# The root of the head norms: square root and reciprocal in place of logarithm and exponential

### Which function is being tuned?

```python
def rms_norm(x, w):
    xf = x.astype(jnp.float32)
    y = xf * lax.rsqrt(jnp.mean(xf * xf, axis=-1, keepdims=True) + EPS)
    return (y * w.astype(jnp.float32)).astype(x.dtype)

def l2_normalize(x):
    xf = x.astype(jnp.float32)
    return xf * lax.rsqrt(jnp.sum(xf * xf, axis=-1, keepdims=True) + EPS)
...
q = rms_norm(q, sb_q_norm_w[l])
k = rms_norm(k, sb_k_norm_w[l])
...
gq = l2_normalize(gq)
gk = l2_normalize(gk)
```

### Which lines change?

The logarithm and the exponential with scale -0.5 on ScalarE become one square root on ScalarE, from PSUM into `rt`. VectorE takes the reciprocal of `rt` in place, ahead of its multiply. The PSUM bank is given back to TensorE by the square root. The semaphore `step` now orders VectorE's reciprocal before its multiply.

```diff
                             act.wait_ge(ss_full, n + 1)
                             if n >= 8:
                                 act.wait_ge(scaled, n - 7)
-                            nc.scalar.activation(rt[:, n % 8, :], pa[:, n % 4, :], ACT.Ln, scale=1.0 / count,
-                                                 bias=eps[:, 0:1]).then_inc(step, 1)
-                        for n in group:
-                            act.wait_ge(step, n + 1)
-                            nc.scalar.activation(rt[:, n % 8, :], rt[:, n % 8, :], ACT.Exp, scale=-0.5
-                                                 ).then_inc(root_ready, 1)
+                            nc.scalar.activation(rt[:, n % 8, :], pa[:, n % 4, :], ACT.Sqrt, scale=1.0 / count,
+                                                 bias=eps[:, 0:1]).then_inc(root_ready, 1)
...
                         if n >= 4:
-                            pe.wait_ge(step, n - 3)
+                            pe.wait_ge(root_ready, n - 3)
...
                         dve.wait_ge(root_ready, n + 1)
+                        nc.vector.reciprocal(rt[:, n % 8, :], rt[:, n % 8, :]).then_inc(step, 1)
+                        dve.wait_ge(step, n + 1)
                         gain = columns_of(n)
```

### Where does the old version spend its time?

One profiled execution on the slowest core, in us unless ns is written; L12 is line 12 of the kernel. 1 busy time (PEld: TensorE's weight loads), 2 busy tenths in 40 slices (PEclk: granted clock), 3 DMA queues, 4 the chain that ended last, 5 costly groups with the idle time before them and its releaser, 6 DMA issues. The chain is left out here.

```text
span 3869.0 us, 32333 instructions
## 1 busy us (share of the span) xinstructions
PE 3022.9 (78%) x10884; PEld 1959.7 (51%) x10884; DVE 1879.2 (49%) x3542; ACT 937.4 (24%) x1761; POOL 1239.8 (32%) x1227
## 2 busy tenths in 40 slices
PE   6999979777869789577799986666756776686787
PEld 6886658533557378377778775222322322232232
DVE  5743542243342436344352436666567557654443
ACT  2122222533223834511133232111111111111111
POOL 0000000022100000133300003777767777676665
PEclk7999989956789889799999998888878888787788
DMA  6531223100122012000022324999999999999997
GB/s 215 194 132 44 89 64 98 44 2 1 44 87 76 1 34 98 5 1 0 0 66 98 109 104 174 350 367 356 376 359 357 374 375 376 360 364 385 373 354 308
DMA packets 227134, 697.80 MB, mean 180 GB/s; under 512 B 22068, under 2 KB 24372, under 8 KB 226615
## 3 DMA queue, kind: packets, MB, share of 16 engines
q0 software_dynamic: 147456, 536.94, 36.3%
q1 hardware_dynamic: 79560, 159.43, 12.2%
HBM read 690.00 MB, written 6.30 MB: 180 GB/s over the span
## 5 line engine op out<-in xcount | busy, mean ns | idle before, releaser
L2238 DVE CUSTOM_DVE_ANT_0 proj_banks<-u_rows,h 128x1024 f32<-128x1024 f32 x512 | 626.1, 1240 | 451.6 <-DMA u_rows<-in_peer_u_dram,eidx 376.7
L2219 POOL DMA_INDIRECT u_rows<-in_peer_u_dram,eidx x512 | 517.4, 1011 | 592.6 <-DVEq L2260 436.7
L2314 PE MATMUL work_banks<-v_rows,diag 128*128 128x512 f32 x1024 | 500.4, 643 | 221.5 <-issue 175.2
L218 DVE TENSOR_TENSOR weights_low<-weights_raw,weights_high 128x2048 fp32r<-128x2048 f32 x108 | 247.5, 2292 | 522.2 <-ACT weights_high L213 511.7
L2314 PEld LDWEIGHTS work_banks<-v_rows,diag 128*128 128x128 f32 x1024 | 207.8, 205 | 506.6 <-issue 506.1
L2314 PE MATMUL work_banks<-x_res,diag 128*128 128x512 f32 x512 | 294.5, 716 | 214.3 <-issue 146.8
L276 PE MATMUL proj_banks<-h_low,weights_high 128*128 128x512 f32 x896 | 355.8, 397 | 26.3 <-DVE weights_low L218 9.1
L213 ACT CAST weights_high<-weights_raw 128x2048 fp32r<-128x2048 f32 x108 | 206.0, 1908 | 653.8 <-PE proj_banks L276 631.4
L276 PE MATMUL proj_banks<-h_high,weights_low 128*128 128x512 f32 x896 | 353.5, 394 | 0.0
L276 PE MATMUL proj_banks<-h_high,weights_high 128*128 128x512 f32 x896 | 353.4, 394 | 0.0
L1239 POOL TENSOR_SCALAR fox_lg<-fox_lg,fox_sm 128x128 f32<-128x128 f32 (+1 forms) x64 | 68.3, 1084 | 784.0 <-DVE fox_sm L1219 784.0
(11 more groups left out here) (397 smaller groups left out, 4761.5 us busy)
## 6 DMA issues: line engine op xcount, KB each, us to landing
weights_raw<-in_w_in_dram SPq DMA_DIRECT2D x36, 1024.0 KB, 5.1
weights_raw<-in_ret_w_in_dram SPq DMA_DIRECT2D x24, 1024.0 KB, 5.2
ret_gate<-in_mod_w_dram SPq DMA_DIRECT2D x20, 1024.0 KB, 8.4
weights_raw<-in_fox_w_in_dram SPq DMA_DIRECT2D x16, 1024.0 KB, 5.6
weights_raw<-in_ret_w_out_dram SPq DMA_DIRECT2D x8, 1024.0 KB, 5.1
weights_raw<-in_peer_w_q_dram SPq DMA_DIRECT2D x8, 1024.0 KB, 5.1
u_rows<-in_peer_u_dram,eidx POOLq DMA_INDIRECT x512
ret_v<-in_mod_w_dram SPq DMA_DIRECT2D x4, 1024.0 KB, 13.6
```

What stands on the lines that cost most here:

```text
L218: nc.vector.tensor_tensor(wlo[h][:, :, :], raw[h][:, :, :], whi[h][:, :, :].bitcast(F32), ALU.subtract).then_inc(w_split[h], 1)
L2219: nc.gpsimd.indirect_dma_start(out=ur[:, s, e, :] if table is u_tab else v_row(s, e), out_offset=None, in_=table, in_offset=bass.IndirectO ...
L2238: nc.vector.tensor_tensor_reduce(out=trash[:, e % 2, :], in0=ur[:, g % 2, e, :], in1=h3[:, t, :], scale=1.0, scalar=0.0, op0=ALU.mult, op1 ...
L2314: last = nc.tensor.matmul(pa[:, 2 * (t % 2) + half, :], diag[:, s, e, :], v_row(s, e)[:, half * CW:(half + 1) * CW], start=(first and e == 0),
```

### How fast was the old version?

| | |
|---|---|
| time, median of 3 runs | 3867.6 us (3866.41 to 3871.01) |
| the profiled execution: time / span | 3870.8 us / 3869.0 us |
| TensorE busy | 3022.9 us (78%) |
| VectorE busy | 1879.2 us (49%) |
| ScalarE busy | 937.4 us (24%) |
| mean granted TensorE clock | 0.863 of full speed |
| 730.0 to 772.5 us (first call): TensorE, VectorE, ScalarE busy | 20.60, 10.60, 38.49 us |
| ScalarE table loads in the four calls | 24 of 1283 ns |

### What was expected?

VectorE was to bound the four phases at about 4.07 us per tile. Added 27.6, 25.8, 13.8 less 1.3, about 15 and 1.3 us make about 82, perhaps 2 more for the clock: 3951 us, range 3933 to 3967.

### What happened to the run time?

The kernel now needs 2.2% more time.

| | before | after |
|---|---|---|
| time, median of 8 runs | 3867.0 us (3863.0 to 3875.7) | 3951.5 us (3942.0 to 3957.8) |
| ratio to before | 1 | 1.0215 (95% interval 1.0200 to 1.0229) |
| profiled execution: time / span | 3870.8 / 3869.0 us | 3946.0 / 3943.9 us |
| TensorE, VectorE, ScalarE busy | 3022.9, 1879.2, 937.4 us | 3018.5, 2041.2, 891.2 us |
| mean granted TensorE clock | 0.863 | 0.855 |

The kernel became 84.5 us slower. VectorE is busy 162 us longer and ScalarE 46 us less.

A forecast was written before the change was run, and what follows sets the result against it.

The forecast's parts named there:

- The size of the reciprocal: VectorE's reciprocal over 512 columns per tile, carried on at 6.25 ns a column from narrower ones: about 3.35 us.
- VectorE as the bound: In the four phases between barriers VectorE needs about 4.07 us per tile; ScalarE and TensorE run ahead.
- The sum by phase: What the four phases add, with 1.3 us for a later table load: together about 82 us.
- Forgetting attention: First phase, 16 tiles: from 37.5 us to 65.1, counted from the end of the first root, adding 27.6.
- the stick-breaking q: Phase of 8 tiles: put at about 15 us added.
- the stick-breaking k: Phase of 8 tiles: from 18.8 us to 32.6, adding 13.8, less 1.3 for the first table load, now absent.
- the delta rule: Phase of 16 tiles, multiply 0.63 us: from 38.7 us to 64.5, adding 25.8.
- The small terms: Beyond the phases: 1.3 us for a table load and perhaps 2 for the TensorE clock.
- a table load that the next exponential needs: On ScalarE, in the phase that follows: 1.3 us added.
- a lower TensorE clock: TensorE's clock starts lower after the longer stretches: perhaps 2 us more.
- The rival: Wide reciprocals stream at 0.69 us, VectorE needs 1.4 us per tile, kernel near 3815 us; chance of faster 0.05.

### Why the prediction held

**The main cause.** The kernel became 84.5 us slower because VectorE's reciprocal over a 128 x 512 tile takes 3.35 us. In series with the multiply that makes 4.05 us per tile, and VectorE becomes the bound of the four head-norm phases, which stand between barriers and overlap with nothing else. They grew from 130.3 to 210.6 us. With the reciprocal alone replaced by an operation of 0.42 us on the same tile the kernel took 3812.5 us, which is 55.7 us faster than the kernel before (3868.2 us in those runs).

**The size of the reciprocal.** No reciprocal wider than 32 columns ran in the kernel before. The prediction carried the cost on in a straight line, 178 ns at 4 columns and 353 at 32, to 3.35 us at 512; it measured 3347 ns. This step carried the forecast. It went 16 times beyond the widest reciprocal seen, from two points; a third in the same trace lies on the line too, 203 ns at 8 columns, where 178 + 4 x 6.25 gives 203. The Trainium skill, on its page "VectorE: DVE Perf Modes" (section "First, the fixed hardware budget"), says that the reciprocal runs as an iterated division on a pipe that adds in one slice, one of its stages. The trace agrees as far as the cost goes, 3347 ns against 422 for a multiply and add on that tile; no run here shows how the division is done.

**VectorE as the bound.** The prediction had 4.07 us per tile, with ScalarE and TensorE running ahead; it is 4.05, and the square root now waits up to 3.36 us for VectorE to free a buffer. That a bound hides the other engine's savings was tested: with logarithm and exponential put back on ScalarE, but the reciprocal kept, the kernel took 3972.2 us, only 21 us more than with the square root. The first roots of the four phases, which come later there, account for 19.9 us of it.

**The sum by phase.** Forgetting attention was to add 27.6 us and added 27.5 (41.9 to 69.4); the stick-breaking q about 15, given without its working, and 14.6 (21.0 to 35.6); the stick-breaking k 12.5, and 13.0 (23.3 to 36.3); the delta rule 25.8, and 25.2 (44.1 to 69.3). The delta rule's 64.5 us after the change is 0.3 more than its own terms give: with a multiply of 0.63 in place of 0.69, a tile takes 4.01 us, and 16 take 64.2. Together that is 80.9 forecast and 80.3 measured.

**The small terms.** Beyond the phases the prediction allowed 1.3 us for a table load that the next exponential needs, and perhaps 2 for a lower TensorE clock. The load is there, 1283 ns ahead of the first exponential of the stick-breaking attention. The Trainium skill, on the page "ScalarE: Activation LUTs" (section "What ACT_TABLE_LOAD costs"), has the same 1283 ns and counts a drain of about 1380 ns beside it for each switch. Here this load begins 0.02 us behind the activation ahead of it and the next activation 0.01 us behind the load, so no drain shows.

The prediction counted one load that comes back. Six do: one ahead of the first exponential of the forgetting attention, one here, and four in the delta rule. The four head norms have 2 loads in place of 24, but the whole kernel has 59 in place of 75. Little of it reaches the end. The forgetting attention's first exponential starts 6.9 us behind its phase in place of 6.7, and the part with the delta rule's four didn't grow. In the kernel with the operation of 0.42 us in the reciprocal's place, which has the load ahead of the stick-breaking attention too, that attention took 102.9 us, against 102.65 before without it, at the same granted clock of 0.84 and 0.97 in its two parts.

The changed kernel's attention took 5.1 us more in its profiled execution, at 0.72 and 0.92. So the 5.1 us go with the clock and hardly with the load. What lowered the clock isn't settled: with logarithm and exponential put back TensorE idled for 25.3 us ahead of the attention, in place of 24.9, and the attention took 103.2 us. So the 3.3 us for load and clock together were a guess that nothing here confirms.

**The rival.** The prediction named a wide reciprocal at streaming speed as the way to the other side and priced it at 3815 us. With an operation of 0.42 us in the reciprocal's place, and not the rival's 0.69, the kernel took 3812.5. So the price was about right. A reciprocal at that speed did not occur.

**What was luck.** The mechanism and the large terms held, but the agreement of 3951 us with 3951.5 is closer than the forecast could be: the eight runs of the changed kernel spread over 15.8 us, and the small terms were not settled.

### What carries over to other kernels?

When work moves from one engine to another, cost the new operation at its own width: take the same operation at two narrower sizes from the trace, and see whether its cost grows per column as others do. A reciprocal here cost eight times a multiply and add on the same tile, so that 26 us of exponentials (the busy time of the 48, which overlap a little) and 21 us of table loads (16 fewer in the whole kernel, of 1283 ns) were traded for 161 us. Then ask which engine bounds the phase afterwards, since what the other engine saved here counted only until its first result was there. Count as well the table loads that the removed work spared to what follows it: of the 22 that left the four phases, six came back elsewhere.

### What did the runs show of the hardware?

The reciprocal's cost is a straight line in the columns from 4 to 512: 178 ns at 4, 203 at 8, 352 at 32 and 3347 at 512, about 6.24 ns per column. A single column took 145 or 164 ns, where the line gives 159. The multiply and add by constants on the 128 x 512 tile took 422 ns, and the multiply by the factor 692 to 752.

The granted TensorE clock after about 25 us of near idleness was not the same each time: 0.72 on average in the first 41 us in one execution and 0.79 in another, after stretches of 0.58 and 0.63, and 0.79 also after TensorE had been busy for 17.0 of 25.8 us. Each is a mix of the levels 1.2 and 2.4 GHz.

A switch of ScalarE's table took 1283 ns, and between a logarithm and an exponential it came each time: 24 loads for 12 groups of four of each in the four head norms.
